# Prompt attention by pairs of key heads, with high products first and a reordered head

**Profiler page.** One profiled execution on the slowest core, in us unless ns is written; L12 is line 12 of the kernel. 1 busy time (PEld: TensorE's weight loads), 2 busy tenths in 40 slices (PEclk: granted clock), 3 DMA queues, 4 the chain that ended last, 5 costly groups with the idle time before them and its releaser, 6 DMA issues.

```text
span 2290.8 us, 43897 instructions
## 1 busy us (share of the span) xinstructions
PE 2272.0 (99%) x18258; PEld 2235.6 (98%) x18258; DVE 1215.3 (53%) x1290; ACT 954.0 (42%) x1066; POOL 18.0 (1%) x20
## 2 busy tenths in 40 slices
PE   7999999999999999999999999999999999999999
PEld 7998999999999999999999899999999999999999
DVE  5765656555555555444455366565555555554443
ACT  6544344443434334334454235453343434333332
POOL 0000000000000000000000020000000000000000
PEclk9999999999999999999999899999999999999999
DMA  6644465656565655555565384656556555656654
GB/s 207 231 145 129 127 169 179 182 180 179 169 192 173 184 174 184 168 193 182 178 199 157 102 253 147 199 168 191 175 183 181 177 182 170 188 179 190 192 183 132
DMA packets 217579, 405.13 MB, mean 177 GB/s; under 512 B 15440, under 2 KB 29392, under 8 KB 217312
## 3 DMA queue, kind: packets, MB, share of 16 engines
q1 hardware_dynamic: 201360, 384.94, 54.2%
q10 hardware_dynamic: 16112, 18.63, 2.6%
HBM read 395.67 MB, written 9.93 MB: 177 GB/s over the span
## 4 chain that ended last, share of the span: by engine, by line
PE 97%; DVE 1%; ACT 1%; issue 0%; DMA 0%; SPq 0%; ACTq 0%
PE ps L517 91%; PE ps L577 1%; PE ps L833 1%; DVE wlo L414 1%; PE ps L596 0%; PE ps L804 0%; PE ps L801 0%; DMA raw<-in_w_in_even 0%; PE ps L843 0%; PE ps L579 0%; PE ps L871 0%; PE ps L589 0%; PE ps L532 0%; ACT whi L405 0%; PE ps L553 0%
## 5 line engine op out<-in xcount | busy, mean ns | idle before, releaser
L414 DVE TENSOR_TENSOR wlo<-raw,whi 128x1024 fp32r<-128x1024 f32 (+1 forms) x746 | 886.5, 1203 | 851.7 <-ACT whi L405 850.8
L405 ACT ACTIVATE whi<-raw 128x1024 fp32r<-128x1024 f32 (+1 forms) x746 | 763.5, 1038 | 897.3 <-PE ps L517 881.6
L517 PE MATMUL ps<-xh,whi 128*128 128x264 f32 x3904 | 1121.8, 287 | 11.8 <-DVE wlo L414 10.5
L517 PE MATMUL ps<-xl,whi 128*128 128x264 f32 x3904 | 1113.7, 285 | 0.0
L517 PE MATMUL ps<-xh,wlo 128*128 128x264 f32 x3904 | 1113.1, 285 | 0.0
L517 PEld LDWEIGHTS ps<-xh,whi 128*128 128x128 f32 x3904 | 740.7, 190 | 16.3 <-issue 13.5
L517 PEld LDWEIGHTS ps<-xl,whi 128*128 128x128 f32 x3904 | 739.1, 189 | 0.6
L517 PEld LDWEIGHTS ps<-xh,wlo 128*128 128x128 f32 x3904 | 737.3, 189 | 0.0
L517 PE MATMUL ps<-hh,whi 128*128 128x264 f32 x1920 | 546.7, 285 | 0.6 <-DVE gbuf L1330 0.6
L517 PE MATMUL ps<-hl,whi 128*128 128x264 f32 x1920 | 546.2, 285 | 0.0
L517 PE MATMUL ps<-hh,wlo 128*128 128x264 f32 x1920 | 545.7, 284 | 0.0
(11 more groups left out here) (213 smaller groups left out, 622.2 us busy)
## 6 DMA issues: line engine op xcount, KB each, us to landing
raw<-in_w_gate SPq DMA_DIRECT2D x176, 512.0 KB, 4.1
raw<-in_w_up SPq DMA_DIRECT2D x176, 512.0 KB, 4.3
raw<-in_w_down SPq DMA_DIRECT2D x176, 512.0 KB, 3.7
raw<-in_w_in_even SPq DMA_DIRECT2D x72, 512.0 KB, 4.1
raw<-in_w_in_odd SPq DMA_DIRECT2D x66, 512.0 KB, 3.8
raw<-in_w_out_odd SPq DMA_DIRECT2D x32, 512.0 KB, 4.2
raw<-in_w_out_even SPq DMA_DIRECT2D x16, 512.0 KB, 4.5
raw<-in_w_out_even SPq DMA_DIRECT2D x32, 256.0 KB, 4.1
```

The source lines that it names most:

```text
L405: ins = act.activation(dst, src, ACT.Copy)
L414: ins = dve.tensor_tensor(dst, src, hi.bitcast(F32), ALU.subtract)
L517: mm = pe.matmul(ps[:, bank + t, 0:T], w[:, s, c:c + P], r[:, k0 + kk, :], start=first and kk == 0 and m == 0, stop=last and kk == 1 and m ...
```

**Starting point.**

| what | value |
|---|---|
| median of three runs | 2291.34 us |
| profiled execution, its own time | 2292.57 us |
| its span | 2290.8 us |
| TensorE (PE) busy | 2272.0 us, 99% |
| VectorE (DVE) busy | 1215.3 us, 53% |
| ScalarE (ACT) busy | 954.0 us, 42% |
| chain that ended last, TensorE's share | 97% |
| granted TensorE clock, mean | 0.995 of full speed |

**Task.**

```python
def rms_norm(x, g):
    x32 = x.astype(jnp.float32)
    y = x32 * lax.rsqrt(jnp.mean(x32 * x32, axis=-1, keepdims=True) + EPS)
    return (y * g.astype(jnp.float32)).astype(x.dtype)

def sink_attention(q, k, v, mask, sinks):
    s = jnp.einsum('...qhgd,...khd->...hgqk', q, k).astype(jnp.float32) * (HEAD_DIM ** -0.5)
    s = jnp.where(mask[..., None, None, :, :], s, NEG_INF)
    sink = sinks.astype(jnp.float32).reshape(A_KV_HEADS, A_GROUP, 1, 1)
    m = jnp.maximum(jnp.max(s, axis=-1, keepdims=True), sink)
    p = jnp.exp(s - m)
    p = p / (jnp.sum(p, axis=-1, keepdims=True) + jnp.exp(sink - m))
    return jnp.einsum('...hgqk,...khd->...qhgd', p.astype(v.dtype), v)
# 16 query heads in 4 groups, 4 key heads of width 64, 2 blocks of 128 queries, window 128
```

**Change tried.** Five things are changed.

- An item of attention is a pair of key heads (four items, eight units apart, in place of eight items four units apart). The scores of the two heads are issued in turn; one lies in rows 0 to 63 of its operands and the other in rows 64 to 127. The two products with V are issued in turn as well, and write columns 0 to 63 and 64 to 127.
- The mask is no longer added by a bf16 product with an identity on TensorE. VectorE adds it while it moves the scores from PSUM to SBUF, and the maximum and the exponential are taken there. The turned probabilities come five units after the scores, the product with V one unit after that.
- In a unit, all products with the high weights come first and wait for the high part alone; the products with the low weights follow, behind a second wait. The last unit of a group that is evicted by tiles keeps both of them in each tile.
- In the head the vectors are loaded ahead of x, the first activation is Ln and not Copy, the high part of x no longer waits for the running sum of squares, and the low part of x goes ahead of that sum.
- ScalarE's and VectorE's loops over groups in the output projections and the first layer's down projection are unrolled; the first half of the convolution moves from unit 40 to unit 44.

```diff
-                pe.wait_ge(lo_done, at_turn(pe, i, step, n + 1))
                 s = n % RING
+                by_tile = single and last
+                pe.wait_ge(lo_done if by_tile else hi_done, at_turn(pe, i, step, n + 1))
...
+                def hi_part(t):
+                    for kk in range(2):
+                        c = kk * COLS + t * P
+                        for m, r in enumerate((yhi, ylo)):
+                            pe.matmul(ps[:, bank + t, 0:T], whi[:, s, c:c + P], r[k0 + kk],
+                                      start=first and kk == 0 and m == 0, stop=False)
+
+                def lo_part(t):
+                    for kk in range(2):
+                        c = kk * COLS + t * P
+                        mm = pe.matmul(ps[:, bank + t, 0:T], wlo[:, s, c:c + P], yhi[k0 + kk],
+                                       start=False, stop=last and kk == 1)
+                    return mm
...
+                    hi_part(t)
+                    if by_tile:
+                        mm = lo_part(t)
+                        if t < 3:
+                            mm.then_inc(tile_done, 1)
+                if not by_tile:
+                    pe.wait_ge(lo_done, at_turn(pe, i, step, n + 1))
+                    for t in range(4):
+                        mm = lo_part(t)
                 mm.then_inc(units_done, 1)
...
-                for g in range(GRP):
-                    out = psf[:, 4 * 512 + g * nk:4 * 512 + (g + 1) * nk]
-                    pe.matmul(out, qk[r:r + HD, 4 * p + g, q * P:(q + 1) * P], qk[r:r + HD, 8 + p, 0:nk],
-                              start=True, stop=False)
-                    mm = pe.matmul(out, identb[:, :], maskb[:, 2 * P - nk:2 * P], start=False, stop=True)
-                mm.then_inc(sc_done, 1)
...
+                for g in range(GRP):
+                    for h in range(2):
+                        rows = slice(HD * h, HD * (h + 1))
+                        out = psf[:, (4 + 2 * h) * 512 + g * nk:(4 + 2 * h) * 512 + (g + 1) * nk]
+                        mm = pe.matmul(out, qk[rows, 4 * p + g, q * P:(q + 1) * P], qk[rows, 8 + p, 0:nk], start=True, stop=True)
+                mm.then_inc(sc_done, 1)
...
+            def attend(i):
+                q, p, nk = pair(i)
+                pe.wait_ge(pT_ok, 2 * i + 2)
                 for kb in range(nk // P):
...
+                    for h in range(2):
+                        kv = 2 * p + h
+                        mm = pe.matmul(ps[HD * h:HD * (h + 1), 4, :], vT[:, kb, kv * HD:(kv + 1) * HD], pT[:, h, kb, :],
+                                       start=kb == 0, stop=kb == nk // P - 1)
                 mm.then_inc(pv_done, 1)
...
+                if 0 <= i < 4 and at == 0:
                     scores(i)
-                if at == 3 and 0 <= i < 8:
+                if 0 <= i < 4 and at == 5:
                     probs_T(i)
+                if 0 <= i < 4 and at == 6:
+                    attend(i)
...
+            act.dma_start(vec[:, :], a["vectors"]).then_inc(d_vec, 16)
             act.dma_start(x[:, 0:2, :], a["x_chunks"][:, 0:2, :]).then_inc(d_first, 16)
-            act.dma_start(vec[:, :], a["vectors"]).then_inc(d_vec, 16)
...
-            own(act.activation(small_a[:, :], eps[:, :], ACT.Copy))
+            own(act.activation(small_a[:, :], eps[:, :], ACT.Ln))
...
+                own(dve.tensor_tensor(prob[:, h, :, 0:nk],
+                                      psf[:, (4 + 2 * h) * 512:(4 + 2 * h) * 512 + 4 * nk].rearrange("p (g k) -> p g k", g=4),
+                                      mask, ALU.add))
+                own(dve.reduce_max(small[:, b:b + 4], prob[:, h, :, 0:nk], AX))
...
-                if u in (0, 2, 4):
-                    add_squares(0, u // 2 + 1)
                 if u == 5:
                     norm_factor(0)
                 if u == 0:
                     norm_rest(2, 8, V_MIX)
                 if u == 2:
                     norm_rest(3, 12, V_MIX)
+                if u in (0, 2, 4):
+                    add_squares(0, u // 2 + 1)
```

More of the change, by code:

```diff
@@ L56 @@
 EVEN_GROUPS = 9
-ATT = 31
+ATT = 32
 U_EVEN = 0
@@ L161, in decoder_step @@
         x = put("x", [P, KC, T], 1024)
-        xh = put("xh", [P, KC, T], after("x"), F32R)
-        xl = put("xl", [P, KC, T], after("xh"), F32R)
+        xh_t = put("xh", [P, KC, T], after("x"), F32R)
+        xl_t = put("xl", [P, KC, T], after("xh"), F32R)
+        xh, xl = ([z[:, c, :] for c in range(KC)] for z in (xh_t, xl_t))
         raw = put("raw", [P, RING, 2 * COLS], after("xl"))
@@ L177, in decoder_step @@
         vec = put("vec", [P, NVEC], after("cst"))
-        maskb = put("maskb", [P, 2 * P], after("vec"), BF16)
-        identb = put("identb", [P, P], after("maskb"), BF16)
-        eps = put("eps", [P, 1], after("identb"))
+        eps = put("eps", [P, 1], after("vec"))
         small = put("small", [P, 64], after("eps"))
@@ L199, in decoder_step @@
         vT = put("vT", [P, 2, 256], after("vF"))
-        pT = put("pT", [P, 2, 512], after("vT"))
+        pT = put("pT", [P, 2, 2, 512], after("vT"))
         conv_in = put("conv_in", [P, 4, 282], after("pT"))
@@ L216, in decoder_step @@
         yh, yl = hh, hl
+        hh_c, hl_c = ([z[:, c, :] for c in range(FC)] for z in (hh, hl))
         vtok = put("vtok", [P, 2, 1024], ya)
@@ L562, in kv_T, with pair @@
                 mm.then_inc(kv_ps, 1)
-            def item(i):
-                q, kv = divmod(i, NKV)
-                return q, kv, kv // 2, HD * (kv % 2), P * (q + 1)
+            def pair(i):
+                q, p = divmod(i, 2)
+                return q, p, P * (q + 1)
             def scores(i):
-                q, kv, p, r, nk = item(i)
+                q, p, nk = pair(i)
                 pe.wait_ge(kv_tok, 1)
-                pe.wait_ge(maskb_ok, 2)
                 if i:
-                    pe.wait_ge(exp_done, i)
+                    pe.wait_ge(o_done, i)
@@ L580, in scores @@
                 mm.then_inc(sc_done, 1)
             def probs_T(i):
[L583 to L586, removed]
-                for kb in range(nk // P):
-                    for g in range(GRP):
[L589 to L597, removed]
+                q, p, nk = pair(i)
@@ new lines, in probs_T @@
+                pe.wait_ge(pn_done, 2 * i + 2)
+                for h in range(2):
+                    for kb in range(nk // P):
+                        for g in range(GRP):
+                            mm = pe.transpose(ps[:, 4 + 2 * h + kb, g * P:(g + 1) * P], prob[:, h, g, kb * P:(kb + 1) * P], ident)
+                    mm.then_inc(pt_done, 1)
+            def attend(i):
+                q, p, nk = pair(i)
+                pe.wait_ge(pT_ok, 2 * i + 2)
+                for kb in range(nk // P):
+                    for h in range(2):
+                        kv = 2 * p + h
+                        mm = pe.matmul(ps[HD * h:HD * (h + 1), 4, :], vT[:, kb, kv * HD:(kv + 1) * HD], pT[:, h, kb, :],
+                                       start=kb == 0, stop=kb == nk // P - 1)
@@ L604, in dec_scores @@
             def dec_scores():
-                pe.wait_ge(exp_done, 8)
+                pe.wait_ge(o_done, 4)
                 pe.wait_ge(d_kc, 16)
@@ L658, in _ @@
                     kv_T()
[L659 to L662, removed]
+                i, at = divmod(u - ATT, 8)
+                if 0 <= i < 4 and at == 0:
                     scores(i)
-                if at == 3 and 0 <= i < 8:
+                if 0 <= i < 4 and at == 5:
                     probs_T(i)
+                if 0 <= i < 4 and at == 6:
+                    attend(i)
                 if u == 64:
@@ L696, in out_proj @@
                                 taken = (tiles - 2, at_turn(pe, i, 1, G))
-                            unit(U + IN_UNITS * h + j, yh, yl, 2 * order[j], 4 * h, j == 0, j == IN_UNITS - 1,
+                            unit(U + IN_UNITS * h + j, hh_c, hl_c, 2 * order[j], 4 * h, j == 0, j == IN_UNITS - 1,
                                  i=i, step=2 * IN_UNITS, taken=taken)
@@ L729, in ffn @@
                             pe.wait_ge(hid_done, hid)
-                        unit(U2 + DN_UNITS * q + j, hh, hl, 2 * j, 4 * (q % 2), j == 0, j == DN_UNITS - 1,
+                        unit(U2 + DN_UNITS * q + j, hh_c, hl_c, 2 * j, 4 * (q % 2), j == 0, j == DN_UNITS - 1,
                              single=layer == 1 and q == 3)
@@ L993, in exps @@
+            def exps(i, h):
+                nk = pair(i)[2]
+                b = 24 * h
+                act.wait_ge(negm_done, 2 * i + h + 1)
                 for g in range(GRP):
-                    act.activation(prob[:, i % 2, g, 0:nk], psf[:, 4 * 512 + g * nk:4 * 512 + (g + 1) * nk], ACT.Exp,
-                                   scale=HD ** -0.5, bias=small[:, b + 4 + g:b + 5 + g],
-                                   accum_out=small[:, b + 12 + g:b + 13 + g])
+                    act.activation(prob[:, h, g, 0:nk], prob[:, h, g, 0:nk], ACT.Exp, scale=HD ** -0.5,
```

(83 more changed lines are left out.)

61 lines of the change are left out of this document (24 added, 37 removed).

**Outcome.** The kernel now needs 1.1% less time.

The changed kernel takes 2266.9 us (median of four runs, 2266.24 to 2267.45), against 2291.78 us before (four runs in the same session). The ratio is 0.9891, with a 95% interval of 0.9879 to 0.9903: 24.9 us less.

A forecast was written before the change was run, and what follows sets the result against it. TensorE, busy for 99% of the span, was taken to bound the kernel. The terms 6 + 9 + 4 + 2 + 1 gave 22 us less, 2269 us; the forecast was 2270 us, range 2262 to 2282.

The forecast's parts named there:

- The main cause: Attention on TensorE: forecast as the largest term, through mask products going and score products and products with V alternating halves.
- Bound by TensorE, so count TensorE's work: Whole kernel: TensorE is busy for 99% of the span, so what counts is work taken from it.
- Mask products, 6 us: Attention: 16 mask products at 0.22 us and 16 over 128 keys at 0.16 go, about 6 us less.
- Scores on alternate halves, 9 us: Attention: score products on alternating row halves run together, saving 0.35 times 16 plus half of 0.42 for 16 narrow ones.
- Products with V, 4 of at most 5.7 us: Attention: products with V, 11.5 us in all, alternate by columns; 5.7 us go if they overlap, 4 counted.
- Switching between half as many pieces, 2 us: Attention: half as many pieces spares perhaps 2 us of switching.
- VectorE's new work fits into the five units: Attention: VectorE's mask additions, about 1.2 us for a wide head, fit into five units of 2.9 us.
- The head, 1 us: Head: start about 1.4 us earlier, mostly lost at the next wait; early Ln saves a 1.28 us load; 1 counted.
- High products first gain nothing after the head: Units after the head: issuing high products first gains nothing, as TensorE hardly waits there.
- The second wait stops TensorE's issue: Strongest way to slower: some 0.05 us in each of 728 units, 36 us, about 2305 us; slower had chance 0.03.

**Why the prediction was right, and where it was not.**

The kernel before took 2291.8 us, the changed one takes 2266.9, and the forecast was 2270 us, 2262 to 2282. The side, the range and the main cause were right. The sum was 22 us and the outcome 24.9, and that it came so near is partly luck: two of its terms were mis-sized against each other, one was too small, one had no row behind it and gave half, one depends on the clock of the execution, and a cause worth 5.5 us was put at nothing.

**The main cause.** Attention's products on TensorE, which is busy for 99% of the span, became cheaper: 20.1 of the 26.3 us by which the traces differ lie between the turning of V and the first decoding scores. Two things of like size make them. The mask products no longer stand between the score products, in half as many blocks (10.3 us), and the two key heads of a pair lie on different halves of the array and run at the same time (10.3 us). With both heads computed on the same half, which leaves out the second head's own scores, and everything else kept, the kernel took 2277.2 us, 10.3 more; 5.2 of it were scores and 5.1 products with V.

**Bound by TensorE, so count TensorE's work.** Right. Its busy time fell by 26.7 us and the span by 26.3.

**Mask products, 6 us.** Mis-sized; it measures 10.3 us, of which I estimate 0.8 as the entry into four fewer blocks. I took 0.16 and 0.22 us for each, the distance from a mask product to the next score product. But the score product in front of it, 0.62 us, was itself made longer by the switch. Without masks a wide score product on its own half costs 0.46 us, and a mask product in a block with others 0.12. With 32 mask products added ahead of the scores, in blocks, the kernel took 2270.6 us, and the blocks themselves 3.1 us. The other 7.2 us of the 10.3, less that 0.8, were paid for alternating between float32 products of 64 rows and bf16 products of 128 that are added onto them. Whether the type, the rows or the adding costs it was not tried.

**Scores on alternate halves, 9 us.** Mis-sized the other way; it measures 5.2 us. The row it rested on, four products of this shape in 1.06 us in the second layer, carried over well: eight take 1.93. But I compared it with 0.62 us, which held the switch as well. The two errors nearly cancel: 15 us were forecast for both, and the score blocks lost 15.5.

The Trainium skill, "TensorE: Matmul & The Clock Gate", Part 3 (packing small matmuls), says that products on different row groups of the array run concurrently, their starts about 4 ns apart. The trace agrees that they run together; here the two heads' products start 7 ns apart.

**Products with V, 4 of at most 5.7 us.** Too small: the blocks went from 11.5 to 5.8 us. The overlap of the column halves makes 5.1 of it, half as many blocks the rest. The same section of the Trainium skill says that a weight load overlaps products in flight only when the row groups differ. Here both heads use all 128 rows and differ in columns, the second head's weight load starts 5 ns after the first head's product, and four products of 512 columns take 1.87 us, against 3.58 on the same columns; where that page of the Trainium skill and the measurement differ, the measurement decides. The section of the Trainium skill also says that products start and end strictly in program order. With the heads' order undone (each head's two products with V, and its four scores, issued together), the second head's product, third in the program, by its chain of records started 13 ns after the first, and the kernel took 2270.6 us, 3.7 more, not the 10 to 16 expected for an order without overlap.

**Switching between half as many pieces, 2 us.** No row stood behind this term. The products with V, both heads in one block but on the same half, take 10.9 us and not 11.5: 0.6 us for half as many blocks. The score blocks add the 0.8 us estimated above, and turning the probabilities takes 0.3 us more than before (4.9, from 4.6). That makes about 1 us, and not 2.

**VectorE's new work fits into the five units.** Nearly. TensorE waits for no probabilities, but it does wait 1.0 us for a group's eviction: VectorE stands 1.69 us waiting for ScalarE to take the attention output, and then runs a piece of the convolution before it evicts. The fit was judged for the scores alone, not for what follows the product with V.

**The head, 1 us.** Not settled: between nothing and 1.0 us in the traces. The first product was to start about 1.4 us earlier. The wait for the high part alone does give 1.3 (7.83 us instead of 9.17, with the old head put back), but loading the vectors ahead of x takes 0.65 of it away, and the changed kernel starts at 8.48. That the earlier start would be lost before the norm sum was foreseen. It is more than lost: the norm sum starts 0.46 us later, at 34.35 us, after an idle wait of 5.3 us where it was 3.8. The saved table load of 1.28 us does show: VectorE first uses the norm factor at 43.58 us, against 44.23. But TensorE then runs at half clock for longer. The time after the norm sum, in the windows of the two traces (us, busy us of each engine, PEclk, DMA share, GB/s), first before:

```profile
37.20:44.00 6.80, 6.25 (x50) 6.01 (x48) 2.28 (x5) 5.92 (x9) 0.00 (x0) 0.99 0.15 55
```

and after:

```profile
37.60:44.00 6.40, 6.40 (x44) 6.30 (x43) 2.93 (x7) 4.75 (x8) 0.00 (x0) 0.80 0.17 61
```

The granted clock was 0.80 of full speed against 0.99, at its level of 1.2 GHz until about 40.1 us, when the products' starts come 0.12 us apart again and not 0.22. Before, TensorE waited 1.3 us after two more units for the norm factor, and a longer stretch at half clock would have gone into that wait; now it doesn't wait, and pays for it. How much differs between executions. Four kernels that have the new head and are the same so far came back to full clock between 38.20 and 40.47 us and began to turn V between 120.30 and 121.00 us, and one with the new head and a single wait in each unit, whose idle wait was 4.0 us and which was back at 37.34 us, at 119.90; before the change it was 120.84 us, and with the old head put back 120.87. The kernel with the old head put back took 2268.5 us, 1.6 more than the changed one, with ranges that overlap.

**High products first gain nothing after the head.** Wrong, and this is the step that failed outright: it put at nothing what gives 5.5 us. Issuing the products of a unit in the new order shortens the mean distance between two starts from 121.81 to 121.49 ns. It is 7.6 ns in a unit, and 5.5 us in 728 of them. With the unit issued as before the kernel took 2271.4 us and its stretch of 264 units 772.22 us, as before the change; with the new order and only one wait it took 2266.8 us and 770.20 us, as the changed kernel. So it is the order and not the earlier wait. I had looked for waits, and there are none; a distance that is 0.3% shorter shows in no row of waits. Why this order is faster was not tried.

**The second wait stops TensorE's issue** (the way to 2305 us). It costs nothing: a stretch of 264 units takes 770.20 us with it and without it.

The remaining terms of the 26.3 us are small: of the 1.6 us in the stretch with the second layer's mixing, about 0.7 belong to the order in its 98 units, and before the change TensorE ran at half clock there for 13.6 us, after it for 10.2. That gives up to 1.7 us by itself (half of 3.4), and differs from run to run. A wait for the eviction of a group there grew from 0.6 to 1.1 us.

**What to carry to other kernels.**

Products of 64 rows or 64 columns cost about half if their neighbours in the program lie on the other half, for columns as for rows (here 0.24 us against 0.46, and 0.47 against 0.89); a single head's products leave half the array empty. Don't put a product of another kind between them to save a pass of VectorE: here it cost more than its own pass, because the products around it got longer. When sizing what goes away, take the pair's distance apart only with a row in which the partner stands alone; and when TensorE is always busy, measure the mean distance between products over a long stretch, since 0.3% of it was a fifth of this gain.

**What the runs showed of the hardware that was not expected.**

- The order of products within a unit matters with no wait in sight. High-high and high-low products of a unit together, then the low ones: 121.49 ns from start to start. High, high, low in turn: 121.81 ns. The six kernels with the new order took 770.20 us for the same 264 units, the two with the old order 772.22.
- Products on different halves overlap when they aren't neighbours: with four score products of one head ahead of those of the other, eight wide ones took 2.89 us, between 1.93 in turn and 3.65 on one half. Four products with V, two of one head ahead of two of the other, took 1.87 us as in turn.
- A wide float32 score product of 64 rows and a bf16 mask product of 128 rows take 0.84 us in turn, against 0.24 and 0.12 each in blocks, the first with its halves overlapped (0.46 without).
- Starting TensorE earlier ahead of a wait that another engine ends lengthened its idle time and, behind it, the stretch at half clock. After idle waits of 3.8 to 4.0 us ahead of the norm sum (three traces) the granted clock stood at half for 3.4 us, after waits of 5.1 to 5.3 us (five traces) for 6.8. With the old head put back, TensorE still waited 1.3 us for the norm factor afterwards, so the slow stretch cost nothing; without that wait the turning of V began at 119.90 us where the half clock ended first (37.3 us), and at 121.00 where it ended last (40.5 us).
